# Scan state kept twice (plain and block-diagonal), with the gate phase's rows and steps moved

### Which function is being tuned?

```python
def step(S, inp):
    r_t, w_t, k_t, v_t, a_t, b_t = inp
    sa = jnp.einsum('bhij,bhj->bhi', S, a_t)
    S = S * w_t[:, :, None, :] + sa[..., None] * b_t[:, :, None, :] + v_t[..., None] * k_t[:, :, None, :]
    return S, jnp.einsum('bhij,bhj->bhi', S, r_t)
...
for d, reverse in enumerate((False, True)):
    ...
        y, state = rwkv7_scan(r, decay, k_dir, v, -kk, b_vec, state, reverse)
        y_sum[s] = y_sum[s] + y
...
def even_output(p, y, bon, conv_w, lnx_w, lnx_b, w_out):
    a_out = short_conv_branch(p[..., :A_COLS], conv_w)
    z_b = p[..., A_COLS + RWKV_SHIFT_COLS:]
    rw = head_group_norm(y, lnx_w, lnx_b) + bon
    b_out = rw.reshape(rw.shape[:2] + (RWKV_WIDTH,)) * jax.nn.silu(z_b.astype(jnp.float32))
    return jnp.concatenate([a_out, b_out.astype(p.dtype)], axis=-1) @ w_out
```

### What does the change do?

- **State in two forms.** Beside `St` there is `Sd`, which holds a pair of heads as a block-diagonal 128x128 matrix. `state_w` and `state_read` use it with all 128 rows: 8 matmuls a chunk instead of 16 in each. All of W now lies in `bC`, so its sum with MV is one instruction a direction instead of two, and U goes to `bD`. `state_s` writes `Sd` in two instructions a direction (one for each half of the partitions) and then `St` in one more.
- **Masks by direction.** The four masks after each Gram step go direction by direction, no longer bank by bank.
- **Weights earlier.** The high and low parts of the first weight tile of the gate phase are made within the scan (ACT after block 1, POOL after block 2), no longer at its end, and the second tile is loaded from there.
- **Gate phase.** The four convolution rows have a buffer each (two of them in the room of `tin`'s second half) and are loaded first. The three steps on a row of y on DVE, formerly one after another, have additions of finished units between them; means and variances are taken one unit earlier.
- Some scan buffers share room (`corner`, `lm`).

```diff
-                def masked(n, q, h):
-                    for d in range(2):
+                def masked(n, q, d):
+                    for h in range(2):
                         done(dve, ("g0", "g1")[q], d, n, h)
...
                     for p in range(4):
-                        for h in range(2):
-                            for d in range(2):
-                                o, c = 256 * h + 64 * p, half(ORDER[d][e])
-                                last = mm((bC, bD)[h][d][c, o:o + 64], ar[half(h), n % 3, d, p, 0, c], St[half(h), d, p], start=True, stop=True)
-                                if p == 3 and h == 1:
-                                    last.then_inc(S["W", d], 1)
+                        for d in range(2):
+                            c = half(ORDER[d][e])
+                            last = mm(bC[d][c, 128 * p:128 * p + 128], ar[:, n % 3, d, p, 0, c], Sd[:, d, p].rearrange("c h i -> c (h i)"),
+                                      start=True, stop=True)
+                            if p == 3:
+                                last.then_inc(S["W", d], 1)
...
-                        for h in range(2):
-                            for d in range(2):
-                                c, r = half(ORDER[d][e]), half(h)
-                                last = mm(bC[d][r, 64 * p:64 * p + 64], St[r, d, p], ar[r, n % 3, d, p, 1, c], start=True, stop=True)
-                                if p == 3 and h == 1:
-                                    last.then_inc(S["YS", d], 1)
+                        for d in range(2):
+                            c = half(ORDER[d][e])
+                            last = mm(bC[d][:, 64 * p:64 * p + 64], Sd[:, d, p].rearrange("c h i -> c (h i)"), ar[:, n % 3, d, p, 1, c],
+                                      start=True, stop=True)
+                            if p == 3:
+                                last.then_inc(S["YS", d], 1)
...
-                        for h in range(2):
-                            o = slice(256 * h, 256 * h + 256)
-                            tt(W[c, d, o], (bC, bD)[h][d][c, o], MV[c, n % 2, d, o], ALU.add).then_inc(S["Wev", d], 1)
+                        tt(W[c, d], bC[d][c], MV[c, n % 2, d], ALU.add).then_inc(S["Wev", d], 1)
...
                     for d in range(2):
                         pc = g.PC[:, d, first_token(d, n) // CH + ORDER[d][e]]
                         done(dve, "stmp", d, n, e)
-                        tt(St[:, d], tmp[:, d], pc.unsqueeze(2).broadcast_to([P, 4, CH]), ALU.mult).then_inc(S["snew", d], 1)
+                        for h in range(2):
+                            r = half(h)
+                            tt(Sd[r, d, :, h], tmp[r, d], pc[r].unsqueeze(2).broadcast_to([CH, 4, CH]), ALU.mult).then_inc(S["snew", d], 1)
+                    for d in range(2):
+                        pc = g.PC[:, d, first_token(d, n) // CH + ORDER[d][e]]
+                        tt(St[:, d], tmp[:, d], pc.unsqueeze(2).broadcast_to([P, 4, CH]), ALU.mult).then_inc(S["splain", d], 1)
...
-                low_of_tile(nc, pool, ring, 0)
-                load_tile(pool, ring, 1)
+                    if n == 2:
+                        low_of_tile(nc, pool, ring, 0)
+                        load_tile(pool, ring, 1)
+                        pool.wait_ge(ring.lo_done, 1)
...
-                high_of_tile(nc, act, ring, 0)
+                    if n == 1:
+                        high_of_tile(nc, act, ring, 0)
...
-                load_conv(0)
-                load_conv(1)
-                load_x(0)
-                load_conv(2)
-                load_conv(3)
-                for m in range(1, KD):
+                for p in range(4):
+                    load_conv(p)
+                for m in range(KD):
                     load_x(m)
...
-                add(0, 6)
+                add(0, 5)
                 for p in range(1, 4):
-                    u = 4 * p + 2
+                    u = 4 * p + 1
                     centre(p)
                     split_y(p - 1)
-                    add(u, u + 3)
+                    add(u, u + 2)
+                    norm_y(p)
+                    add(u + 2, u + 3)
+                    bias_y(p)
+                    add(u + 3, u + 4)
                     gate_y(p)
-                    add(u + 3, u + 4)
```

More of the change, by code:

```diff
@@ L830, in phase_scan @@
     names = ["g0", "g1", "trV", "trBK", "MV", "P", "Z", "lastP", "lastZ", "W", "U", "YS",
-             "mk0", "mk1", "z0", "Zbase", "X", "Pm", "Zadd", "zdiag", "zf", "Wev", "stmp", "snew", "y",
+             "mk0", "mk1", "z0", "Zbase", "X", "Pm", "Zadd", "zdiag", "zf", "Wev", "stmp", "snew", "splain", "y",
              "halves", "blocks", "Uev", "Vev", "BKev", "MVev", "Pev", "y1", "ysum", "Zs"]
     reps = {"Zs": 2 * NL, "g0": 2, "g1": 2, "mk0": 2, "mk1": 2, "Vev": 2, "blocks": 2, "trBK": 2, "BKev": 2, "P": NL, "Z": NL, "Pm": NL, "Zadd": NL, "X": NL + 1,
-            "W": 2, "U": 2, "YS": 2, "Wev": 4, "Uev": 2, "stmp": 2, "snew": 2, "y1": 2, "y": 2, "ysum": 2}
+            "W": 2, "U": 2, "YS": 2, "Wev": 2, "Uev": 2, "stmp": 2, "snew": 4, "splain": 2, "y1": 2, "y": 2, "ysum": 2}
     S = {(x, d): g.sem(f"sc_{x}{d}") for x in names for d in range(2)}
@@ L862, in phase_scan @@
         Bt, MV, Zf = sb("Bt", [P, 2, 2, 2, BANK]), sb("MV", [P, 2, 2, BANK]), sb("Zf", [P, 2, 2, 8, CH])
-        dg, Z, X, P5 = (sb(x, [P, 2, 8, 32]) for x in ("diag", "Z", "X", "P5"))
+        dg, Z, X = (sb(x, [P, 2, 8, 32]) for x in ("corner", "Z", "X"))
+        P5 = dg
         mD, Pm = sb("mD", [P, 2, 8, CH]), sb("Pm", [P, 2, 8, CH])
@@ L866, in phase_scan @@
         W = sb("W", [P, 2, BANK])
-        St, tmp, y = sb("S", [P, 2, 4, CH]), sb("Stmp", [P, 2, 4, CH]), sb("y", [P, 2, 2, 4, CH])
+        Sd, St, tmp, y = sb("S_heads", [P, 2, 4, 2, CH]), sb("S", [P, 2, 4, CH]), sb("Stmp", [P, 2, 4, CH]), sb("y", [P, 2, 2, 4, CH])
         m1, mx = sb("m1", [P, 2, 2, CH]), sb("mx", [P, 2, 2, 32])
         lmh = sb("lm_halves", [P, 2, NL, CH])
-        lm, hm, am, eye = sb("lm", [P, 2, NL, 32]), sb("hm", [P, CH]), sb("am", [P, 2]), sb("eye", [P, 32])
+        lm = tmp[:, 0].rearrange("p a c -> p (a c)").rearrange("p (d l c) -> p d l c", d=2, l=NL)
+        hm, am, eye = sb("hm", [P, CH]), sb("am", [P, 2]), sb("eye", [P, 32])
         bAB = [ctx.enter_context(nc.psum_tensor(f"sc_bAB{d}", [P, 2 * BANK], F32)) for d in range(2)]
@@ L952, in mask_v @@
                                 k = half(1 - q)
-                                last = mm(bB[d][half(q), 64 * j:64 * j + 64], M[k, n % 2, d, q, j, 0], UV[k, n % 2, d, q, j],
+                                o = 64 * (2 * (j % 4) + j // 4)
+                                last = mm(bB[d][half(q), o:o + 64], M[k, n % 2, d, q, j, 0], UV[k, n % 2, d, q, j],
                                           start=True, stop=True)
@@ L1008, in state_w @@
                         for d in range(2):
-                            done(pe, "snew", d, m, f)
+                            done(pe, "snew", d, m, 2 * f + 1)
                             done(pe, "y1", d, m, f)
@@ L1012, in state_w @@
                     else:
-                        pe.wait_ge(zeroed, 1)
+                        pe.wait_ge(zeroed, 2)
                     settle()
                     for p in range(4):
-                        for h in range(2):
-                            for d in range(2):
-                                o, c = 256 * h + 64 * p, half(ORDER[d][e])
-                                last = mm((bC, bD)[h][d][c, o:o + 64], ar[half(h), n % 3, d, p, 0, c], St[half(h), d, p], start=True, stop=True)
-                                if p == 3 and h == 1:
-                                    last.then_inc(S["W", d], 1)
+                        for d in range(2):
[4 more added lines that the diff above has]
+                                last.then_inc(S["W", d], 1)
                 def state_u(n, e):
                     for d in range(2):
-                        done(pe, "Wev", d, n, 2 * e + 1)
+                        done(pe, "Wev", d, n, e)
                         if e == 0:
@@ L1031, in state_u @@
                             o, c = slice(64 * j, 64 * j + 64), half(ORDER[d][e])
-                            last = mm(bC[d][c, o], Zf[c, n % 2, d, j], W[c, d, o], start=True, stop=True)
+                            last = mm(bD[d][c, o], Zf[c, n % 2, d, j], W[c, d, half(2 * (j % 4) + j // 4)], start=True, stop=True)
                             if j == 7:
@@ L1212, in state_s @@
                         done(dve, "YS", d, n, e)
+                        if n or e:
+                            done(dve, "splain", d, *((n, 0) if e else (n - 1, 1)))
                         tt(tmp[:, d].rearrange("c p i -> c (p i)"), St[:, d].rearrange("c p i -> c (p i)"),
@@ L1225, in _ @@
                 nc.vector.memset(St[:], 0.0).then_inc(zeroed, 1)
+                nc.vector.memset(Sd[:], 0.0).then_inc(zeroed, 1)
+                dve.wait_ge(zeroed, 2)
                 dve.wait_ge(consts, 96)
@@ L1306, in state_u @@
```

(43 more changed lines are left out.)

### Where does the old version spend its time?

How to read it: one execution, slowest core, us unless ns; L and a number is a source line. 1 busy time by engine, 2 the same in 40 slices (tenths; PEclk the granted TensorE clock), 3 DMA queues, 4 the chain that set the end, 5 groups by cost and what they waited for, 6 DMA issues and landing times. The chain is left out here.

```text
span 3410.2 us, 59625 instructions
## 1 busy us (share of the span) xinstructions
PE 3096.1 (91%) x25098; PEld 2566.2 (75%) x25098; DVE 2020.2 (59%) x2939; ACT 1422.2 (42%) x2147; POOL 456.1 (13%) x349
## 2 busy tenths in 40 slices
PE   8999998788877899797999999999677899999999
PEld 5878877677775779566999987777445688888887
DVE  6846446577663533353555534654443588898887
ACT  4434433233332333364454432542454455454443
POOL 0222221111111212200000022211101100000000
PEclk9999999698887999998999999999789999999999
DMA  8432223423304112325121113112201222221853
GB/s 307 133 130 107 89 95 117 92 65 75 69 20 158 69 58 69 119 101 168 47 63 61 35 69 128 50 56 93 81 19 56 107 85 87 81 87 69 308 161 124
DMA packets 204842, 333.19 MB, mean 98 GB/s; under 512 B 73760, under 2 KB 137376, under 8 KB 201120
## 3 DMA queue, kind: packets, MB, share of 16 engines
q1 hardware_dynamic: 181248, 244.56, 21.8%
q0 software_dynamic: 22464, 84.42, 7.3%
q10 hardware_dynamic: 864, 0.38, 0.0%
HBM read 238.48 MB, written 90.83 MB: 97 GB/s over the span
## 5 line engine op out<-in xcount | busy, mean ns | idle before, releaser
L60 PE MATMUL ev_ps<-h_hi,even_ring_hi 128*128 128x512 f32 (+1 forms) x792 | 288.0, 364 | 1.3 <-DVE late_area L808 1.3
L62 PE MATMUL ev_ps<-h_hi,even_ring_lo 128*128 128x512 f32 (+1 forms) x792 | 280.4, 354 | 0.0
L61 PE MATMUL ev_ps<-h_lo,even_ring_hi 128*128 128x512 f32 (+1 forms) x792 | 280.4, 354 | 0.0
L60 PE MATMUL ff_ps<-ff_op,ff_w_hi 128*128 128x512 f32 x672 | 263.5, 392 | 13.9 <-DVE ff_w_lo L3560 11.0
L62 PE MATMUL ff_ps<-ff_op,ff_w_lo 128*128 128x512 f32 x672 | 262.8, 391 | 0.0
L61 PE MATMUL ff_ps<-ff_op,ff_w_hi 128*128 128x512 f32 x672 | 262.7, 391 | 0.0
L60 PEld LDWEIGHTS ev_ps<-h_hi,even_ring_hi 128*128 128x128 f32 x792 | 149.6, 189 | 39.9 <-issue 19.8
L3127 ACT ACTIVATE ma_e<-ma_s,ma_nm 128x1280 f32<-128x1280 f32 x64 | 84.9, 1327 | 216.8 <-DVE ma_nm L3163 216.8
L61 PEld LDWEIGHTS ev_ps<-h_lo,even_ring_hi 128*128 128x128 f32 x792 | 149.7, 189 | 21.7 <-issue 1.7
L62 PEld LDWEIGHTS ev_ps<-h_hi,even_ring_lo 128*128 128x128 f32 x792 | 149.6, 189 | 21.2
L60 PEld LDWEIGHTS ff_ps<-ff_op,ff_w_hi 128*128 128x128 f32 x672 | 127.1, 189 | 41.3 <-DVE ff_w_lo L3560 14.8
(11 more groups left out here) (568 smaller groups left out, 8303.5 us busy)
## 6 DMA issues: line engine op xcount, KB each, us to landing
w_up_raw<-in_w_up SPq DMA_DIRECT2D x48, 512.0 KB, 4.5
w_up_raw<-in_w_down SPq DMA_DIRECT2D x34, 512.0 KB, 4.9
even_ring_raw<-in_ev_w_in POOLq DMA_DIRECT2D x33, 512.0 KB, 3.8
late_area<-in_ada_w SPq DMA_DIRECT2D x32, 512.0 KB, 5.1
ffn_mid<-h POOLq DMA_DIRECT2D x24, 512.0 KB, 2.9
ff_mem<-ffn_mid SPq DMA_DIRECT2D x24, 512.0 KB, 11.1
ar<-late_area SPq DMA_DIRECT2D x8, 1280.0 KB, 5.2
bk<-late_area SPq DMA_DIRECT2D x8, 1280.0 KB, 7.1
```

The lines of the kernel that those rows point to most:

```text
L60: nc.tensor.matmul(out, w_hi, x_hi, start=start, stop=False, skip_group_check=resumed)
L61: nc.tensor.matmul(out, w_hi, x_lo, start=False, stop=False, skip_group_check=resumed)
L62: return nc.tensor.matmul(out, w_lo, x_hi, start=False, stop=stop, skip_group_check=resumed)
```

### How fast was the old version?

| | |
|---|---|
| time, median of 3 runs | 3419.05 us (3417.14 to 3419.57) |
| the profiled execution's own time | 3411.99 us, span 3410.2 us |
| PE busy / DVE busy / ACT busy / POOL busy | 91% / 59% / 42% / 13% of the span |
| PE matmul records, whole kernel | 25098 |
| granted PE clock, mean | 0.95 |
| 960 to 1000 us (scan): PE / DVE busy of 40 us, granted clock | 31.91 / 27.72, 0.91 |
| 1040 to 1080 us (scan's end, start of the gate phase): the same | 22.90 / 14.54, 0.71 |

### What did the forecast say?

It took the scan to be bound by PE and DVE waiting for each other in turn, so DVE work between those steps counts. Scan +13, weight parts -3 and gate phase -7 gave +3 us on 3419: 3422 us, range 3407 to 3437.

### What happened to the run time?

The kernel needs nearly the same time, 0.45% more.

The changed kernel took 3434.86 us (median of 4 runs, 3431.28 to 3438.02) against 3419.31 us: ratio 1.0045, 95% interval 1.0028 to 1.0063, so 15.5 us slower. Its profiled execution took 3436.60 us.

The account below looks back on a forecast made before the run.

Parts of the forecast that it names:

- The state's writes, forecast at +29 us: Scan: four more DVE instructions a chunk, 1.5 us, nearly all on the path: 2.9 us a block, about 29 us over ten.
- Half as many matmuls save PE little: Scan, PE: each matmul covers twice the rows or columns, and W can no longer run four at a time: +2 us.
- 6 us for W's sums: Scan, DVE: two long instructions instead of four save 0.3 us a chunk, 6 us in all.
- Masks by direction, forecast at -12 us: Scan: direction 0's second Gram step starts after two masks, not three, hiding most of a 1.47 us wait: 1.2 us a block.
- Weight tile and gate phase, forecast at -3 and -7 us: Early weight parts take 2.34 us and a 0.75 us load issue from scan's end; gate phase returns about 7 of 17 us.
- +13 us for the scan: Scan subtotal: 29 for state writes, -6 for W's sums, +2 for matmuls, -12 for masks.
- -10 us behind it: After the scan: 3 us saved for the weight tile and 7 us for the gate phase.
- The rival case: Masks give nothing as PE is not ready, gate phase only moves its waits: 3441 us, clearly slower; chance of slower 0.36.

### Why was the prediction right in direction and off in size?

**The cause.** The change lost 15.5 us because writing the scan's state twice put four more instructions a chunk on VectorE where TensorE (PE) waits for the next result. The kernel before with those writes alone, which nothing read, took 3468.6 instead of 3415.3 us (+53): by its trace about 35 us for the writes themselves and some 21 us because PE, which idled longer for them, then ran its next step at a lower clock. The rest of the new state cost another 21 us (3490.0 with the state as a whole); the traces put 14 us of it in the scan, at the steps with the larger matmuls above all, but these were not timed alone. The other parts gave back 24 us (gate phase and weight tile) and 22 to 27 us (order of the masks, beside the new state). So 75 - 24 - 22 to 27 is +24 to +29 us against 15.5. The sum is open by some 10 us, which intervals of 6 to 7 us to either side of each part allow. The scan itself closes in the traces: +71 us with the state alone, less 26 us for the masks beside it, is +45 us, and the changed kernel's trace has +44.

**The state's writes, forecast at +29 us: right place, too small.** The prediction counted 1.5 us a chunk ahead of a level's mask and of Zf, the result that PE's next Gram step waits for, nearly all on the path. The traces show 1.8 us at both places in the changed kernel: it priced the half-height writes at 0.37 us apiece, though it had read 0.42 us for such an instruction. What it had no term for is the clock: with the longer wait PE idles 2.7 us before the Gram step, not 1.0, and much of that step then ran at a granted clock of 0.50, the lower of TensorE's two levels (1.2 of 2.4 GHz): with the writes alone up to 3.79 us instead of 2.06. The Trainium skill (TensorE: Matmul & The Clock Gate, Part 1) has the clock as a gate that is throttled by default and that activity opens. The traces agree in that 0.50 followed the longer pauses and 1.00 those of 1.04 us, though not in every block.

**"Half as many matmuls save PE little", +2 us less 6 us for W's sums: too low by 18 to 25 us.** The new form costs more than it saves. W, the product of the state with the keys, went from 0.70 to 1.09 us a chunk on PE at full clock, since four 64x64 matmuls used to run side by side; the read of the state grew from 1.2 to 2.0 us. DVE's sums of W do get shorter (1.55 to 1.41 us for a pair of directions, not the 0.3 us forecast), but with the state alone DVE waits 0.4 us longer for them to begin at the first chunk and 0.8 us at the second. The Trainium skill (TensorE: Matmul & The Clock Gate, Part 3) says that matmuls on different tiles of the array run concurrently; the 0.70 us for sixteen small ones against 1.09 us for eight large ones are in line with that. What decided was the time of the stage, and not the number of instructions.

**Masks by direction, forecast at -12 us: right.** Alone they gave -12.2 us, and the 1.2 us a block that was counted. Within the change they gave 22 to 27 us: bank by bank, DVE waits for each direction's Gram step in turn, and so for its lower clock too; by direction it takes 5.8 us from the first mask to the last, not 8.6.

**Weight tile and gate phase, forecast at -3 and -7 us: less than half of what they gave.** Together they gave -24 us. Moving the tile into the scan brought the gate phase's first matmul forward by 6.3 us, not 3, because beside POOL's 2.3 us and the issue of its load some 3 us of the step between the phases went too; why was not tried. In the gate phase the waits for additions and squares fell by 12 us, and with the gaps went the clock's fall: mean matmuls on the squares took 530 instead of 684 ns, and the granted clock stayed at 0.98 to 1.00 where it had dipped to 0.83. Up to the fourth weight tile the phase is 17 us shorter.

**So the sum was near for partly wrong reasons.** +13 us for the scan and -10 us behind it gave +3 us; the traces had +44 and -24 us, and the timed runs +15.5 us. Both halves were too small and their errors had opposite signs, so that 3434.9 us still lies within the stated 3407 to 3437 us is in part luck. In both halves the sum left out that a gap on PE, made or closed, also moves the clock of the matmuls behind it; the larger matmuls and the step between the phases were mis-sized besides. The rival case, the state on the path with the masks giving nothing (3441 us), came nearer by its number (6 us off, the forecast 13), but had the wrong partner, since the masks gave more than forecast.

### What carries over to other kernels?

Where two engines wait for each other in turn, price an added instruction by the gap that it opens on the other engine, and look at the granted clock behind that gap, since a matmul step can slow to nearly half speed for it (3.79 us here, not 2.06). Fewer, larger matmuls are not faster when the small ones already ran side by side in parts of the array (0.70 us became 1.09 here): compare the time of the whole step. Parts of a change do not add up when one hides what another opens, so time a part both alone and taken out.

### What did the runs show of the hardware that was not expected?

- The Gram step ran at a granted clock of 1.00 (2.06 us) in all eight blocks from the third on where PE paused 1.04 us or less right before it (kernel before). With a pause of 1.8 to 2.0 us (changed kernel without the write of the plain state) it did so in five of the eight, with 2.3 to 2.8 us (kernel before with the new writes alone, in three blocks in two parts) in one, and with 2.65 us (changed kernel) in none; in the others part or all of it ran at 0.50, up to 3.79 us.
- A pause is not the whole of it. The kernel before fell to 0.50 too, in steps of the inversion: from 919.2 to 926.0 us the granted clock was 0.50 while PE was busy for 6.46 of the 6.80 us. What set that off was not tried.
- Writing half of the partitions costs VectorE as much as writing all of them: 64x256 took 418 ns and 128x256 took 422 ns, so an operation that is split by halves costs twice.
- Over 690 to 1000 us of the scan the granted clock was 0.92 before, 0.88 in the changed kernel, and 0.82 with the state alone or the writes alone.
